# First half of the experts' down product in three fp32r passes, its weight remainders made by GpSimd

## The diff under test

The first half (k = 0) of the down product takes three fp32r passes; the second half stays in fp32. ScalarE rounds the hidden values while it copies them, and rounds the first half of the down weights (a cast of 128x1024); VectorE makes the remainder of the hidden values, GpSimd that of the weights. The four last stores of `acc` get a semaphore each, and VectorE waits for them one by one among the first weight parts of stream 1.

```diff
 # GpSimd
-            for n in range(5):
-                pool.wait_ge(acc_stored[n], 64 if n == 4 else 16)
+            for t in range(NT):
+                pool.wait_ge(acc_stored[t], 16)
...
+            def split_down_weights(b, i):
+                pool.wait_ge(wd_rounded, 2 * i + b + 1)
+                pool.sem_inc(pool_pace, 1)
+                nc.gpsimd.tensor_tensor(wd_lo[b][:, :], wd_w[b][:, 0, :], wd_hi[b][:, :].bitcast(F32),
+                                        ALU.subtract).then_inc(wd_split, 1)
             gather_ahead(0, 0, 4)
             with pool.Fori(0, last_turn) as i:
                 gather_ahead(1, i, 4 * i + 5)
+                split_down_weights(0, i)
                 scatter_rows(0, i, 4 * i + 6)
                 gather_ahead(0, i + 1, 4 * i + 7)
+                split_down_weights(1, i)
                 scatter_rows(1, i, 4 * i + 8)
+            split_down_weights(0, last_turn)
             scatter_rows(0, last_turn, 4 * last_turn + 5)
+            split_down_weights(1, last_turn)
             scatter_rows(1, last_turn, 4 * last_turn + 6)
 # TensorE, down(b, i)
                 pe.wait_ge(y_ready, 2 * i + b + 1)
+                pe.wait_ge(ht_split, 2 * i + b + 1)
+                pe.wait_ge(wd_split, 2 * i + b + 1)
                 for c in range(2):
-                    for k in range(2):
-                        mm = nc.tensor.matmul(wide[1][:, HALF * c:HALF * c + HALF], hT_exp[:, b, k, :],
-                                              wd_w[b][:, k, HALF * c:HALF * c + HALF],
-                                              start=(k == 0), stop=(k == 1))
+                    cols_c = slice(HALF * c, HALF * c + HALF)
+                    for n, (x, w) in enumerate(((hT_hi, wd_hi), (hT_hi, wd_lo), (hT_lo, wd_hi))):
+                        nc.tensor.matmul(wide[1][:, cols_c], x[:, b, :], w[b][:, cols_c], start=(n == 0), stop=False)
+                    mm = nc.tensor.matmul(wide[1][:, cols_c], hT_exp[:, b, 1, :], wd_w[b][:, 1, cols_c],
+                                          start=False, stop=True)
 # ScalarE
-                act.dma_start(acc_dram[t], xnorm["2"][:, t, :]).then_inc(acc_stored[min(t, 4)], 16)
+                act.dma_start(acc_dram[t], xnorm["2"][:, t, :]).then_inc(acc_stored[t], 16)
...
             def hidden_copied(b, i):
                 act.wait_ge(ht_full, 2 * i + b + 1)
-                nc.scalar.copy(hT_exp[:, b], obank[:, 256 * b:256 * b + 256]
-                               .rearrange("p (k r) -> p k r", k=2)).then_inc(ht_copied, 1)
+                nc.scalar.copy(hT_hi[:, b, :], obank[:, 256 * b:256 * b + P])
+                nc.scalar.copy(hT_exp[:, b, 1, :], obank[:, 256 * b + P:256 * b + 2 * P]).then_inc(ht_copied, 1)
+                act.wait_ge(wd_loaded[b], 16 * i + 16)
+                nc.scalar.copy(wd_hi[b][:, :], wd_w[b][:, 0, :]).then_inc(wd_rounded, 1)
 # VectorE
-            dve.wait_ge(acc_stored[4], 64)
...
+            def split_down(b, i):
+                dve.wait_ge(ht_copied, 2 * i + b + 1)
+                nc.vector.tensor_tensor(hT_lo[:, b, :], obank[:, 256 * b:256 * b + P],
+                                        hT_hi[:, b, :].bitcast(F32), ALU.subtract).then_inc(ht_split, 1)
-            def block_work(b, i, count):
+            def block_work(b, i, count, down_of=None):
...
                 one_hot(1 - b, e, count)
+                if down_of is not None:
+                    split_down(*down_of)
                 split_weights(1 - b, 2 * GU_PARTS * i + GU_PARTS * (b + 1), range(GU_PARTS))
...
+            def first_block_work():
...
+                for q in range(GU_PARTS):
+                    if q == GU_PARTS - 1:
+                        hidden_rows(0, 0)
+                    dve.wait_ge(acc_stored[GU_PARTS + q], 16)
+                    split_weights(1, GU_PARTS, (q,))
...
-            block_work(0, 0, 5)
+            first_block_work()
             with dve.Fori(0, last_turn) as i:
                 next_bases(3 * i + 6)
-                block_work(1, i, 3 * i + 7)
-                block_work(0, i + 1, 3 * i + 8)
+                block_work(1, i, 3 * i + 7, (0, i))
+                block_work(0, i + 1, 3 * i + 8, (1, i))
+            split_down(0, last_turn)
             hidden_rows(1, last_turn)
+            split_down(1, last_turn)
```

More of the change, by code:

```diff
@@ L386, in build @@
         hs_ready = sem("hs_ready")
-        acc_stored = [sem(f"acc_stored{n}") for n in range(5)]
+        acc_stored = [sem(f"acc_stored{t}") for t in range(NT)]
         h_stored = sem("h_stored")
@@ L405, in build @@
         idx_moved = sem("idx_moved")
+        ht_split, wd_rounded, wd_split = sem("ht_split"), sem("wd_rounded"), sem("wd_split")
         pool_pace, sp_pace = sem("pool_pace"), sem("sp_pace")
@@ L494, in build @@
         GU_PARTS = 4
+        RING = 42 * U + 64 + 640
+        wd_hi = [placed(f"wd_hi{n}", RING + n * W_SLOT, D) for n in range(2)]
+        wd_lo = [placed(f"wd_lo{n}", RING + n * W_SLOT + U, D) for n in range(2)]
+        hT_hi = placed("hT_hi", RING + 2 * W_SLOT + 4 * 64, 2, P)
+        hT_lo = placed("hT_lo", RING + 2 * W_SLOT + 4 * 64 + 2 * P, 2, P)
         V_SPLIT = 3
@@ L2135, in block_work @@
                 frames(1 - b, bass.ds(2 * i + 2 * b + 2, 2))
-            block_work(0, 0, 5)
+            def first_block_work():
+                e = dve.value_load(table[0:1, STREAM1 + 1:STREAM1 + 2], min_val=0, max_val=N_EXP - 1)
+                dve.wait_ge(idx_full, 2)
+                one_hot(1, e, 5)
+                for q in range(GU_PARTS):
[3 more added lines that the diff above has]
+                    split_weights(1, GU_PARTS, (q,))
+                split_rows(1, 2)
+                dve.wait_ge(idx_full, 4)
+                frames(1, slice(2, 4))
+            first_block_work()
             with dve.Fori(0, last_turn) as i:
                 next_bases(3 * i + 6)
-                block_work(1, i, 3 * i + 7)
-                block_work(0, i + 1, 3 * i + 8)
+                block_work(1, i, 3 * i + 7, (0, i))
+                block_work(0, i + 1, 3 * i + 8, (1, i))
+            split_down(0, last_turn)
             hidden_rows(1, last_turn)
+            split_down(1, last_turn)
             x = xnorm["3"]
```

## The program it belongs to

```python
def expert_block(args):
    rows, g, e = args
    xb = x_pad[rows]                                  # 128 x 1024
    hb = jax.nn.silu(xb @ wg[e]) * (xb @ wu[e])       # 128 x 256
    return (hb @ wd[e]) * g[:, None]                  # 128 x 1024

yb = lax.map(expert_block, (buf_tok.reshape(nb, EXPERT_BLOCK),
                            buf_gate.reshape(nb, EXPERT_BLOCK), blk_exp))
routed = jnp.zeros((t + 1, d), h.dtype).at[buf_tok].add(yb.reshape(npad, d))[:t]
shared = (jax.nn.silu(xf @ sg) * (xf @ su)) @ sd
```

## Where the time went without the edit

| | |
|---|---|
| median of 3 runs | 2010.54 us (2007.68 to 2011.66) |
| profiled execution, time | 2008.91 us |
| profiled execution, span | 2007.1 us |
| mean granted TensorE clock | 0.972 |
| busy over the span: TensorE, VectorE, ScalarE, GpSimd | 93%, 56%, 41%, 24% |

### Its profile

One profiled execution on the slowest core, in us unless ns is written; L12 is line 12 of the kernel. 1 busy time (PEld: TensorE's weight loads), 2 busy tenths in 40 slices (PEclk: granted clock), 3 DMA queues, 4 the chain that ended last, 5 costly groups with the idle time before them and its releaser, 6 DMA issues.

```text
span 2007.1 us, 27902 instructions
## 1 busy us (share of the span) xinstructions
PE 1860.7 (93%) x8296; PEld 1265.8 (63%) x8297; DVE 1123.7 (56%) x1929; ACT 827.8 (41%) x1416; POOL 482.9 (24%) x457
## 2 busy tenths in 40 slices
PE   6998888998998999998998989999999999999991
PEld 3446647565564778875673447777777777777770
DVE  4785726225444451115124667777777776777764
ACT  3002524234354011126003126655665565656654
POOL 4532001001001330000007003334334343333340
PEclk9998999999998999999999989999999999999996
DMA  5365000000023124031003369989999999999975
GB/s 191 105 116 115 1 22 22 0 1 1 1 105 147 42 87 144 22 111 59 26 1 136 154 229 319 345 303 318 331 356 311 352 315 358 310 321 329 320 213 203
DMA packets 103804, 343.31 MB, mean 171 GB/s; under 512 B 21543, under 2 KB 51355, under 8 KB 78784
## 3 DMA queue, kind: packets, MB, share of 16 engines
q1 hardware_dynamic: 76592, 278.20, 37.3%
q0 software_dynamic: 24960, 59.98, 12.5%
q10 hardware_dynamic: 2192, 4.32, 0.6%
HBM read 301.38 MB, written 60.82 MB: 180 GB/s over the span
## 4 chain that ended last, share of the span: by engine, by line
PE 55%; DMA 25%; DVE 11%; ACT 4%; issue 3%; POOL 1%; POOLq 0%; SPq 0%; DVEq 0%; ACTq 0%
DMA acc<-arena,idx_out 23%; PE psum L871 10%; PE psum L1227 7%; PE psum L1086 4%; PE psum L1247 4%; PE psum L1137 3%; PE psum L1038 3%; PE psum L900 3%; DVE arena L1715 3%; PE psum L1075 3%; PE psum L961 3%; PE psum L929 2%; PE psum L844 2%; DVE negm L1748 2%; PE psum L1116 2%
## 5 line engine op out<-in xcount | busy, mean ns | idle before, releaser
L2083 DVE TENSOR_TENSOR gu_lo<-gu_w,gu_hi 128x1024 fp32r<-128x1024 f32 x296 | 343.1, 1221 | 146.4 <-ACT gu_hi L1584 146.4
L1584 ACT CAST gu_hi<-gu_w 128x1024 fp32r<-128x1024 f32 x296 | 288.9, 1059 | 7.5 <-issue 7.5
L871 PE MATMUL psum<-arena 128*128 128x512 f32 (+1 forms) x640 | 282.3, 601 | 9.1 <-issue 3.2
L1247 PE MATMUL psum<-arena 128*128 128x512 f32 x592 | 273.7, 605 | 1.2 <-ACT arena L1611 1.2
L1227 PE MATMUL psum<-gu_hi,xgT_hi 128*128 128x512 f32 x592 | 237.8, 402 | 1.0 <-DVE xgT_lo L2073 0.9
L1227 PE MATMUL psum<-gu_hi,xgT_lo 128*128 128x512 f32 x592 | 231.7, 391 | 0.0
L1227 PE MATMUL psum<-gu_lo,xgT_hi 128*128 128x512 f32 x592 | 231.5, 391 | 0.0
L816 POOL DMA_INDIRECT acc<-arena,idx_out x74 | 128.4, 1735 | 393.2 <-DMA acc<-arena,idx_out 346.2
L871 PEld LDWEIGHTS psum<-arena 128*128 128x128 f32 (+1 forms) x640 | 120.1, 190 | 162.6 <-issue 160.1
L1748 DVE TENSOR_REDUCE negm<-psum 128x1 f32<-128x256 f32 (+7 forms) x128 | 83.5, 667 | 230.1 <-PE psum L933 229.7
L1618 ACT COPY arena<-psum 128x1024 f32<-128x1024 f32 x74 | 75.1, 1015 | 266.9 <-PE psum L1247 163.9
(11 more groups left out here) (287 smaller groups left out, 2952.3 us busy)
## 6 DMA issues: line engine op xcount, KB each, us to landing
gu_w<-in_exp_wg SPq DMA_DIRECT2D x65, 1024.0 KB, 8.3
gu_w<-in_exp_wu SPq DMA_DIRECT2D x65, 1024.0 KB, 9.2
arena<-in_exp_wd SPq DMA_DIRECT2D x65, 1024.0 KB, 9.9
h_res<-arena SPq DMA_DIRECT2D x16, 512.0 KB, 2.6
arena<-h_res SPq DMA_DIRECT2D x16, 512.0 KB, 7.1
arena<-in_xkv SPq DMA_DIRECT2D x8, 1024.0 KB, 6.6
arena<-in_w_in SPq DMA_DIRECT2D x12, 512.0 KB, 6.8
arena<-in_x SPq DMA_DIRECT2D x8, 512.0 KB, 7.2
```

The source lines that it names most:

```text
L871: mm = nc.tensor.matmul(dst[0:m, HALF * half:HALF * half + HALF], w[:, k, c0:c0 + m], hT[:, k, HALF * half:HALF * half + HALF], start=(k = ...
L1247: mm = nc.tensor.matmul(wide[1][:, HALF * c:HALF * c + HALF], hT_exp[:, b, k, :], wd_w[b][:, k, HALF * c:HALF * c + HALF], start=(k == 0), ...
L1584: nc.scalar.copy(gu_hi[b][:, q // 2, U * (q % 2):U * (q % 2) + U], gu_w[b][:, q // 2, U * (q % 2):U * (q % 2) + U]).then_inc(gu_rounded, 1)
L2083: nc.vector.tensor_tensor(gu_lo[b][:, q // 2, cols_q], gu_w[b][:, q // 2, cols_q], gu_hi[b][:, q // 2, cols_q].bitcast(F32), ALU.subtract) ...
```

## Expected

One serial loop through GpSimd sets the pace: 19.0 us plus 2.4 us of lowered clock, 21.4 us a block, a 785 us loss over 73 blocks, less shorter casts and the earlier start: 2770 us (2640 to 2890).

## On the chip

The edit cost 35.4% of the run time.

| | before | changed |
|---|---|---|
| median | 2011.1 us (2007.68 to 2013.65, 4 runs) | 2721.35 us (2712.05 to 2723.98, 4 runs) |
| ratio, 95% interval | | 1.354 (1.351 to 1.357) |
| profiled execution, time and span | 2008.91, 2007.1 us | 2723.98, 2722.2 us |
| mean granted TensorE clock | 0.972 | 0.846 |

The kernel became 710 us slower. The page's slices after the change (68 us each) show where: from the 19th slice on, in the expert loop, TensorE is busy 5 or 6 tenths, the granted clock is 0.75 of full speed on average (from 1250 to 2600 us), and the DMA engines, which had been at 9 tenths, are about half idle.

What follows compares the result with a forecast made beforehand.

Steps and rivals of the forecast that it cites:

- The main cause: Expert loop: down waits for GpSimd's weight split, queued behind the next block's gather and frames, making one serial loop; slower 0.95.
- The length of a block: Expert loop: 19.0 us of serial links plus 2.4 us for the clock, 21.4 us a block against 10.65 before.
- the shorter casts: Expert loop: casts get shorter where VectorE is quiet, taking back about 0.3 us a block.
- the first 9.7 us: From the first gate/up pass to the frames' end, through hidden rows, row split and transposes: 9.8 us.
- the new cast: ScalarE in the expert loop: its additional 1.06 us and the vanished wait for old scatters about cancel.
- The clock: TensorE after each pause of over 8 us: about 4.8 us of work at half speed, costing about 2.4 us a block.
- Arithmetic on GpSimd: GpSimd's split of the down weights, counted as a 2.45 us link of the serial loop.
- The gain of the passes: TensorE's down product: six fp32r passes, at most 1.74 us, replace about 1.8 us of fp32; 0.3 us a block, 22 in all.
- the other way: GpSimd's gather needs no same-block frames, its split stays a block ahead; ends near 1985 us; faster by over 0.2% 0.04.
- The start: Expert loop begins earlier through tile-by-tile stores, taking back under 5 us.

## Looking back

### Why the prediction was right

Forecast were 2770 us (2640 to 2890) and slower; measured were 2721.35 us, a ratio of 1.354 (1.351 to 1.357).

**The main cause.** The first half of the down product waits for weight remainders that GpSimd makes (its split), and in GpSimd's queue the split stands behind the gather of rows, which waits for the next block's index frames. These are read only 9.7 us after gate and up of that block have begun. Before the change GpSimd ran a block behind, and from 1250 to 1910 us TensorE stood idle for 0.0 us before its down products. The prediction read this from the order of the waits, and it is shown: in the changed kernel TensorE waits 555.6 us in 66 blocks for the remainders; with only the split and the gather exchanged in GpSimd's queue, all work the same, the kernel took 2247.35 us, 474 us less; with the split made by VectorE it took 2003.71 us, a ratio of 0.9975 (0.9959 to 0.9991) to the kernel before.

**The length of a block.** Forecast were 21.4 us, or 21.1 with the shorter casts that the prediction allowed for; measured were 20.43 us, against 10.57 before. 73 times the difference to before is 720 us, the loss and the 8 us won at the start. The terms in the trace, as means over some 64 blocks: from the start of gate and up to the end of the frames 9.7 us (forecast 9.8); index cast 0.70 (1.23); pause to the gather 0.90 (0.9); gather 1.06 (1.25); split 2.40 (2.45); down product with transposes at the lowered clock 5.2 (5.8). Two gaps were put at nothing: 0.42 us from the frames to the index cast and 0.15 us from the split to the down product, together 0.6 us a block. So the terms that were there are too long by 1.5 us together, cast and clock above all, and the missing gaps hid a part of that; that the block came out within 1 us owes something to luck.

**What sets the first 9.7 us.** The prediction told this stretch as gate and up, hidden rows, row split and frames. Its length was right, in every block; but gate and up do not set it. They were done 5.7 us after their start. VectorE worked without a break from its first weight remainder, 3.4 us after that start, to the frames. That remainder waited for ScalarE's first cast of gate weights, which stands in ScalarE's queue behind the copy of the output, for which ScalarE waited for the down product (858.5 us in 65 blocks), and behind the new cast of the down weights, 1.07 us. So the loop closes through ScalarE and VectorE. This is read from the trace; no run took one of these links away alone.

The prediction let the new cast cancel against ScalarE's wait for old scatters, now gone. For the block that it read this holds. There ScalarE had waited 4.53 us for a scatter, and the stretch took 9.8 us:

```profile
1606.41 1.01 ACT L1618 COPY arena<-psum 128x1024 f32<-128x1024 f32 x1 [4.53 <-DMA acc<-arena,idx_out]
```

But in most blocks of the kernel before there was no such delay: of 61 blocks from 1250 to 1900 us the median is 8.7 us and the mean 9.05. To these the changed kernel adds 1.0 us, about the length of the new cast. That 9.8 fits the 9.7 measured is partly luck in the choice of the block.

**The clock.** The prediction took 2.4 us a block, from a pause after which 4.8 us of work had run at 0.50. The mechanism was right and the size too large: down and transposes took 5.2 us, and 3.35 at full clock, which is 1.8 us, since the clock was back mostly 3.6 or 4.2 us into the work. With matmuls added so that TensorE was at work through most of its pause the kernel took 2602.2 us, 119 us or 1.6 us a block less, though in 11 of 69 blocks the clock still fell.

**Arithmetic on GpSimd.** The prediction counted its 2.45 us as a link of the chain only. With the subtraction cut to 8 of 1024 columns and the order kept, the kernel took 2593.33 us: without nearly all the arithmetic 582 of the 710 us stay. What the prediction didn't see, as it didn't yet matter in this order, is a second cost behind the first: with the split moved ahead it runs beside VectorE's weight remainders, and these took 1558 ns in place of 1220, the split 2943 in place of 2399. With that order and 8 columns the kernel took 2036.59 us, so the arithmetic, by its own time, by VectorE's longer one and by the clock (0.90 on average with it, 0.99 without), cost 211 us there. The Trainium skill, "SBUF — State Buffer", section "SBUF: two separate sides", says that a GpSimd instruction that reads SBUF and a VectorE one with two SBUF inputs take a shared pair of ports in turn, each for its whole instruction. The traces agree: GpSimd's 8 columns took 258 ns beside a quiet VectorE and 1312 ns on average beside its subtractions of 1.22 us.

**The gain of the passes.** The prediction allowed 0.3 us a block. As TensorE's time that was right: from the start of the down product to the next gate and up 3.69 us before, and 3.35 with the passes at full clock. In the changed kernel this stretch is a link of the loop, so its saving counts there. For the other way, in which GpSimd keeps its lag, the prediction let the saving reach the end, near 1985 us, and no run bore that out. With VectorE making the split the kernel took 2003.71 us and a block 10.68 us, no less than 10.57 before, while the kernel before with only a semaphore for each of the last four stores, for which VectorE waits one by one, took 2004.06. TensorE stood idle for 0.33 us a block in the run with VectorE's split, about as much as it had saved, nearly all of it for VectorE's row remainders (19.0 us in 650). What makes these late, the scatters in their row (ScalarE's copy waited 119.9 us for them) or the fuller VectorE, no run told apart. With the split left on GpSimd and moved ahead of the gather, the added cost was larger still, as said above.

**The start.** Forecast was that the tile-by-tile stores win under 5 us. The first hidden transposes came at 1183.3 in place of 1191.2 us; at the end, with this part alone changed in the kernel before, 5 us were won (ratio 0.9979, 0.9966 to 0.9993).

**What stays open.** With the split ahead and nearly empty, a block still takes 11.06 us, 27 us over the kernel before in all. In its trace TensorE waits 41.4 us in 59 blocks for the split, and GpSimd, which has to send off one block's scatter ahead of the next split, waits 104.6 us for the scatter before that to land. This may be the rest, but no run took it apart.

### What to carry to other kernels

Before you give an idle engine a new task, look not at its busy share but at what stands ahead of the task in its queue, and at whether somebody on the critical path will wait for it: GpSimd was busy 24% of the time, and its slack was a lag of one block that the new wait abolished. Follow the new wait backwards through the queue until you come to the waiting engine itself; if you do, add the links to one loop, taking for each stretch the engine that ends last and not forgetting the short gaps between engines, and that is the new length of a block. Then look at the clock: here TensorE paused 8 us in every block and ran mostly the first 3.6 or 4.2 us after the pause at half speed, 1.8 us a block.

### What the runs showed of the hardware

After a short pause the clock sometimes falls and sometimes doesn't. In the run with added matmuls TensorE stood idle between them and the down product for 1.2 us in 33 blocks, and the clock stayed at 1.00 in all of them. In 36 blocks it stood for 2.2 to 2.7 us, and in 11 of these the clock fell to 0.50, between 0.1 us before and 1.1 us after the down product began. No row read tells the 11 from the other 25.

GpSimd's index cast of 128x1 took 0.18 us in one block of the changed kernel and 1.23 us in the next, where it started just behind a VectorE instruction of 1.22 us:

```profile
1937.97 1.22 DVE L2083 TENSOR_TENSOR arena<-minus_slot,slot_cols 128x1024 bf16<-128x1024 bf16 x1
...
1938.01 1.23 POOL L790 CAST idx_in<-arena 128x1 int32 x1 [6.33 <-DVE arena L2089]
```

GpSimd's subtraction of 128x1024 fp32 took 2401 ns, and the same one on VectorE 1224 ns. The Trainium skill, "GPSIMD Engine Reference", section "Performance versus the Vector engine", has a measured ratio of 1.96 for an addition of this kind over twice the columns; by these traces it is 1.96 too. The lines are that of the kernel with the split on VectorE, from 1250 to 1900 us:

```profile
L2143 DVE TENSOR_TENSOR wd_lo<-arena,wd_hi 128x1024 fp32r<-128x1024 f32 x61 | 74.7, 1224 | 36.6 <-ACT wd_hi L1624 36.6
```

and that of the changed kernel, from 1250 to 1900 us:

```profile
L831 POOL TENSOR_TENSOR wd_lo<-arena,wd_hi 128x1024 fp32r<-128x1024 f32 x31 | 74.4, 2401 | 0.7
```
